# A one-pass K and V projection and a blockwise gate in an eight-core encoder layer

**Profile.** The page is one execution under the profiler, slowest core; times in us unless marked ns, Lnnn a source line. Parts: engine busy times, 40 slices in busy tenths (PEclk is TensorE's granted clock), DMA queues, the critical chain, the costliest instruction groups (busy, mean ns, idle before and its releaser), DMA issues.

```text
span 2170.8 us, 30858 instructions; the slowest of 8 cores (2160.8 to 2170.8 us)
## 1 busy us (share of the span) xinstructions
PE 1958.7 (90%) x11776; PEld 1023.2 (47%) x11776; DVE 972.7 (45%) x1197; ACT 727.4 (34%) x983; POOL 154.2 (7%) x272
## 2 busy tenths in 40 slices
PE   2679899998888888887899999999999999999991
PEld 0334445554223333333566664466664566644440
DVE  4433202144444444444366662166651266643666
ACT  3243002112777666665532220022220022233441
POOL 0000000000000000000100000000000000000002
PEclk9789899999999999999999999999999999999995
DMA  6466454445201222223954445444444454444313
GB/s 167 107 158 149 81 97 78 78 87 139 87 1 21 49 43 50 46 49 51 152 89 76 73 73 79 80 76 75 75 74 78 82 100 77 71 77 80 64 30 155
DMA packets 57023, 177.75 MB, mean 82 GB/s; under 512 B 9776, under 2 KB 10032, under 8 KB 56752
## 3 DMA queue, kind: packets, MB, share of 16 engines
q0 software_dynamic: 37296, 133.97, 36.6%
q1 hardware_dynamic: 19584, 41.82, 5.8%
HBM read 295.03 MB, written 8.39 MB: 140 GB/s over the span
## 4 chain that ended last, share of the span: by engine, by line
PE 80%; DVE 7%; issue 4%; ACT 3%; DMA 3%; SPq 2%; DVEq 0%; ACTq 0%; POOLq 0%
PE ps L336 80%; DVE big L342 4%; ACT big L339 3%; DVE big L354 2%; SPq L561 2%; DMA big<-xo 1%; DVE big L351 1%; DMA big<-invf 1%; DMA big<-wo 1%; DVE big L345 1%; DVEq L170 0%; DMA big<-xa 0%; ACT L339 0%; DMA big<-big 0%; DVE big L349 0%
## 5 line engine op out<-in xcount | busy, mean ns | idle before, releaser
L336 PE MATMUL ps<-big 128*128 128x342 bf16 (+3 forms) x11776 | 1958.7, 332 | 174.9 <-ACT big L339 88.7
L336 PEld LDWEIGHTS ps<-big 128*128 128x128 bf16 (+2 forms) x11776 | 1023.2, 98 | 1108.9 <-issue 446.5
L339 ACT ACTIVATE big<-big 128x1024 f32<-128x1024 f32 (+8 forms) x493 | 408.1, 847 | 1001.5 <-DVE big L342 774.5
L342 DVE TENSOR_TENSOR big<-big 128x342 f32<-128x342 f32 (+6 forms) x361 | 291.6, 810 | 180.7 <-ACT big L339 154.6
L345 DVE SCALAR_TENSOR_TENSOR big<-big 128x1024 f32<-128x1024 f32 (+2 forms) x226 | 254.2, 1125 | 210.8 <-ACT big L339 201.4
L342 DVE TENSOR_TENSOR big<-ps,big 128x1026 f32<-128x1026 f32 (+6 forms) x197 | 211.9, 1079 | 291.1 <-PE ps L336 229.9
L339 ACT ACTIVATE big<-ps 128x684 bf16<-128x684 f32 (+1 forms) x432 | 285.4, 704 | 160.1 <-PE ps L336 159.7
L342 DVE TENSOR_TENSOR big<-big,ps 128x342 f32<-128x342 f32 (+1 forms) x96 | 83.1, 866 | 212.2 <-PE ps L336 212.2
L339 ACT ACTIVATE big<-ps,big 128x512 bf16<-128x512 f32 x50 | 34.3, 686 | 202.2 <-PE ps L336 202.2
L403 POOL DMA_DIRECT2D big<-wup x88 | 46.5, 528 | 539.1 <-PE ps L336 513.2
L354 DVE COPY big<-ps 128x684 f32<-128x684 f32 x24 | 20.9, 871 | 109.7 <-PE ps L336 109.7
(11 more groups left out here) (26 smaller groups left out, 58.0 us busy)
## 6 DMA issues: line engine op xcount, KB each, us to landing
big<-wup POOLq DMA_DIRECT2D x88, 512.0 KB, 5.1
big<-wo POOLq DMA_DIRECT2D x48, 512.0 KB, 5.1
big<-xa SPq DMA_DIRECT2D x32, 512.0 KB, 6.9
big<-wdn POOLq DMA_DIRECT2D x32, 480.0 KB, 5.0
big<-xo SPq DMA_DIRECT2D x16, 512.0 KB, 7.5
big<-wk POOLq DMA_DIRECT2D x16, 512.0 KB, 8.3
big<-wv POOLq DMA_DIRECT2D x16, 512.0 KB, 11.8
big<-wg POOLq DMA_DIRECT2D x16, 512.0 KB, 5.4
```

Source lines behind the costliest of these rows:

```text
L336: P.op("pe", lambda e: e.matmul(out, lhsT=lhsT, rhs=rhs, start=start, stop=stop), reads=reads, writes=writes, inc=inc)
L339: P.op("act", lambda e: e.activation(out=out, in_=in_, func=func, **kw), reads=reads, writes=writes)
L342: P.op(en, lambda e: e.tensor_tensor(out=out, in0=a, in1=b, op=op), reads=reads, writes=writes)
```

**Old kernel.**

- time, median of 3 runs: 2173.14 us (2173.14 to 2176.59)
- profiled execution: its time: 2172.3 us
- its span, slowest core (all cores): 2170.8 us (2160.8 to 2170.8)
- PE, DVE, ACT, POOL busy: 1958.7, 972.7, 727.4, 154.2 us
- chain of waits: PE, DVE, issue, ACT, DMA, SPq: 80%, 7%, 4%, 3%, 3%, 2%
- granted TensorE clock, mean of each core: 0.971 to 0.976 of full speed

**Computes.**

```python
a = rms_norm(h, g_mix)
z = a @ w_in                                   # (B, S, 5120): q, k, v, gu, gv of 1024 each
q = apply_partial_rope(q, cos, sin)            # first 16 of each 64 dims rotated
k = apply_partial_rope(k, cos, sin)
attn_out = diff_attention(q, k, v, lam, lambda_init, g_subln)
gmlp_out = spatial_gating(gu, gv, ln_g, ln_b, w_spatial, b_spatial)
h = h + concat([attn_out, gmlp_out]) @ w_out
h = h + conv_glu_ffn(rms_norm(h, g_ffn), w_up, conv_w, conv_b, w_down)
gate = sigmoid(rms_norm(h, g_ple) @ w_ple_gate)     # 2048 x 2048
h = h + (p @ w_ple_up) * gate
return rms_norm(h, g_final)
```

**Modification.** K and V are projected in one pass over both halves: K tiles 2 to 7 stay in the six slots while the four blocks of x arrive one after the other; then comes the first half of V for all 16 token tiles, K tiles 0 and 1 for the four blocks, and the second half of V. The rotary tables are computed by DVE at full width (128 x 1024) from angles replicated on all partitions, three steps after each V tile, and multiplied by the norm there; the TensorE transposes and the angle work at the start are gone. Half of the scaling of each x piece moves from DVE to GpSimd. The K moves use six buffers of 512 columns. The spatial weights are loaded behind the last block of x, and their bias sum is issued later. The gate keeps all 16 weight tiles resident (ten more slots in memory that the MLP leaves) and runs over two blocks of 512 columns; the norm and the stores of the first block are issued inside the second.

```diff
-        WU += four(wk_d, 0, 4) + four(wv_d, 0, None) + four(wk_d, 4, 8) + four(wv_d, 1, None)
-        WU += four(wk_d, 0, 4) + four(wv_d, 0, None) + four(wk_d, 4, 8) + four(wv_d, 1, None)
+        WU += four(wk_d, 2, 8) + four(wv_d, 0, None) + four(wk_d, 0, 2) + four(wv_d, 1, None)
...
             tsc(dst[:, k1, c0:c0 + 512], xs[:, 1, :], gcols[:, 0, k1:k1 + 1], None, ALU.mult, None, [R_XS[s], cr["gcols"]],
-                [R_dst[8 + i]])
+                [R_dst[8 + i]], "pool")
...
-        def angles():
-            cpy(posf, posi, [cr["pos"]], [R_ang])
...
-        def rope_tables(t0, n, col0, rstd, R_r, R_t):
-
...
+        def table_steps(which, n, tabs, rstd, R_r, R_t):
...
+            P.dma("sp", lambda e: e.dma_start(out=pi, in_=pos_d[which]), P.new_dsem(), writes=[cr["pos"]])
+            yield
+            cpy(a, pi, [cr["pos"]], [R_ang])
+            tsc(a, a, invf, None, ALU.mult, None, [cr["invf"]], [R_ang])
+            yield
+            for tab, shift in zip(tabs, (math.pi / 2, 0.0)):
+                t = tab[:, 0:n]
+                tsc(k, a, shift, 1.0 / TWO_PI, ALU.add, ALU.mult, [], [R_ang])
+                cpy(ki, k, [], [R_ang])
+                yield
...
+                tt(k, k, t, ALU.add, [R_t], [R_ang])
+                yield
+                tsc(t, k, -math.pi, TWO_PI, ALU.is_lt, ALU.mult, [R_ang], [R_t])
+                tt(k, k, t, ALU.add, [R_t], [R_ang])
+                yield
+                tsc(k, k, -3.14159, 3.14159, ALU.max, ALU.min, [], [R_ang])
+                act(t, k, AF.Sin, [R_ang], [R_t])
+                yield
+                tt(t, t, rstd[:, 0:n], ALU.mult, R_r, [R_t])
+                yield
 
 
...
+        def tok_proj(items, epi, bankset, hook=None):
...
+        XB = [(xgb, R_xgb, 0, xrb, roth, R_roth, 1, 8), (xgb, R_xgb, 1, xrb, roth, R_roth, 1, 12),
+              (xga, R_xga, 0, xra, rown, R_rown, 0, 0), (xga, R_xga, 1, xra, rown, R_rown, 0, 4)]
+        x_src = [xo_d[bk, i] for bk in range(2) for i in range(8)] + [xa_d[bk, i] for bk in range(2) for i in range(8)]
+        x_src += [xh_d[i] for i in range(2)]
...
+        def next_x():
+            if x_src:
+                x_issue(x_src.pop(0))
+
+        def piece(blk, i):
+            xg, R, bk = XB[blk][0:3]
+            load_piece(bk * 512, xg, R[bk], blk % 2, i)
+            next_x()
...
+        def k_mm(t, blk, b):
+            if t not in kslots:
+                (kslots[t],) = take()
+            xg, R, bk, xr = XB[blk][0:4]
+            wt = V(kslots[t].o, BF16, 16, 128)
+            c0 = bk * 512
+            for kc in range(16):
+                pe(ps[:, b, :], wt[:, kc, :], xg[:, kc, c0:c0 + 512], kc == 0, kc == 15, [kslots[t].reg] + xr(c0, 512, kc), [Rb[b]], kc == 15)
+
...
+        def k_rest(t, blk, b):
+            bk, rstd, R_r, half = XB[blk][2], XB[blk][4], XB[blk][5], XB[blk][6]
+            i = kb()
+            tt(KB[i], ps[:, b, :], rstd[:, bk * 512:(bk + 1) * 512], ALU.mult, [Rb[b], R_r[bk]], [R_KB[i]])
+            move(KB[i], R_KB[i], DS_kb[i], rest_pieces(t - 2), 512, kT, R_kT[half], half * 1024 + bk * 512, [])
...
+        def k_rope(blk, b1, b2):
+            bk, half = XB[blk][2], XB[blk][6]
+            c, sn = (TO if half else (TC, TS))
+            R_t = R_tco if half else R_tca[0]
+            c, sn = c[:, bk * 512:(bk + 1) * 512], sn[:, bk * 512:(bk + 1) * 512]
+            tt(RT[0], ps[:, b1, :], c, ALU.mult, [Rb[b1], R_t], [R_RT[0]])
...
+            tt(RT[3], ps[:, b2, :], c, ALU.mult, [Rb[b2], R_t], [R_RT[3]])
+            for which, (p, q, op) in enumerate(((0, 2, ALU.subtract), (3, 1, ALU.add))):
+                i = kb()
+                tt(KB[i], RT[p], RT[q], op, [R_RT[p], R_RT[q]], [R_KB[i]])
+                move(KB[i], R_KB[i], DS_kb[i], rope_pieces(which), 512, kT, R_kT[half], half * 1024 + bk * 512, [])
+
+        def blk_norm(blk):
+            bk, rstd, R_r, T = XB[blk][2], XB[blk][4], XB[blk][5], XB[blk][7]
+            a = blk % 2
+            rstd_bcast(ACC[a][:, 0:512], R_ACC[a], 512, rstd[:, bk * 512:(bk + 1) * 512], R_r[bk], 6)
+            rstd_tok(ACC[a][:, 0:512], R_ACC[a], 4, T, R_rtok[T // 4], 7)
+
         pump(2)
-        for i in range(3):
-            x_issue(xo_d[0, i])
-        cload("pos", posi, pos_d)
+        for i in range(4):
+            next_x()
         cload("invf", invf, invf_d)
         cload("lamv", lamv, lamv_d)
         cload("gsub", gsubc, gsub_d)
-        oth_src = [xo_d[bk, i] for bk in range(2) for i in range(8)][3:] + own_src
-        angles()
...
+        kbank = [0]
+        for blk in range(4):
+            bl = []
+            nxt = list(range(8)) if blk < 3 else []
+
+            def more(n):
+                for _ in range(n):
+                    if nxt:
+                        piece(blk + 1, nxt.pop(0))
+
+            for t in range(2, 8):
+                b = kbank[0] % 6
+                kbank[0] += 1
+                bl.append((t, b))
+                k_mm(t, blk, b)
+                if blk == 3:
+                    release([kslots[t]])
+                if t == 3:
+                    more(2)
+                    blk_norm(blk)
+                    more(2)
+            if blk == 1:
+                lambdas()
+            if blk == 3:
+                cload("lncols", lncols, lncols_d)
+                cload("cw", cw, cw_d)
+                cload("wsT", wsTb, wsT_d, "pool")
+            for t, b in bl:
+                k_rest(t, blk, b)
+                more(1)
+            more(8)
...
+        def pre_steps():
+            load_halo(0, 0)
+            yield
+            load_halo(0, 1)
+            yield
+            yield
+            halo_norm()
+            yield
+            P.inherit(R_tco, R_XS)
+            P.inherit(R_ang, R_XS + R_SQ + R_ACC)
+            yield from table_steps(0, 1024, TO, roth, R_roth, R_tco)
+            yield from table_steps(1, NT, (TC, TS), rown, R_rown, R_tca[0])
+
+        steps = pre_steps()
+
+        def hook():
+            for _ in range(3):
+                next(steps, None)
+
+        vitems = [(xgb, xrb, t) for t in range(8)] + [(xga, xra, t) for t in range(8)]
         for hf_ in range(2):
             for t in range(8):
-                P.inherit(R_V[8 + t][hf_], early)
-        tok_proj(xgb, xrb, range(8), v_epi(0, 8, "act"), [6, 7], hook=own_hook)
-        for t in range(4, 8):
-            tile(t)
-            own_hook()
-        tok_proj(xgb, xrb, range(8), v_epi(1, 8, "act"), [6, 7], hook=own_hook)
-        while own_work:
-            own_hook()
+                P.inherit(R_V[8 + t][hf_], [R_lam])
+        tok_proj(vitems, v_epi(0), [6, 7], hook)
+        for _ in steps:
+            pass
+        for r in R_RT:
+            P.inherit(r, R_SQ + R_ACC)
+        for blk in range(4):
+            b1, b2 = ((0, 1), (2, 3), (4, 5))[blk % 3]
+            k_mm(0, blk, b1)
+            k_mm(1, blk, b2)
+            k_rope(blk, b1, b2)
+        release([kslots[0], kslots[1]])
+        tok_proj(vitems, v_epi(1), [6, 7])
...
+            if hf_ == 1:
+                spatial_bias()
+            tok_proj([(xga, xra, t) for t in range(9)], gv_epi(hf_), [6, 7])
...
+        for i in range(8):
+            sl = Slot(Z3 + 32832 + i * 4096 - 64)
+            P.inherit(sl.reg, R_act[0:15] + R_hg)
+            wfree.append(sl)
+        for i in range(2):
+            sl = Slot(Z4 + 20480 + i * 4096)
+            P.inherit(sl.reg, R_act[15:31])
+            wfree.append(sl)
+        pump()
+        wgs = take(16)
...
+        def blk_rstd(bk, b):
+            c0 = bk * 512
+            pe(ps[:, b, :], onesf, hac3[:, c0:c0 + 512], True, True, [R_hc[bk], R_c], [Rb[b]], True)
+            tsc(rffn[:, c0:c0 + 512], ps[:, b, :], 1.0 / D, EPS, ALU.mult, ALU.add, [Rb[b]], [R_rb[bk]])
+            lnexp(rffn[:, c0:c0 + 512], R_rb[bk])
...
+        def final(bk, j, en):
+            c0 = bk * 512
+            hd = h[:, j, c0:c0 + 512]
+            tt(hd, hd, rffn[:, c0:c0 + 512], ALU.mult, [R_rb[bk]], [R_hb[bk][j]], en)
+            P.dma("sp", lambda e: e.dma_start(out=y_d[j, :, c0:c0 + 512], in_=hd), DS_y[j % 4], reads=[R_hb[bk][j]])
...
+        def emit_a(bk, j, s, ga):
+            c0 = bk * 512
+            tt(gt[s], ps[:, ga, :], rffn[:, c0:c0 + 512], ALU.mult, [Rb[ga], R_rb[bk]], [R_gt[s]])
+            act(gt[s], gt[s], AF.Sigmoid, [], [R_gt[s]])
...
+        def emit_c(bk, j):
+
+            if j > 0:
+                ac = hac3[:, bk * 512:bk * 512 + 512]
+                tt(ac, ac, sqc[j % 2], ALU.add, [R_s2[j % 2]], [R_hc[bk]])
+
+        def emit_b(bk, j, s, pb_):
+            c0 = bk * 512
+            hd = h[:, j, c0:c0 + 512]
+            tt(gt[s], ps[:, pb_, :], gt[s], ALU.mult, [Rb[pb_]], [R_gt[s]])
+            tt(hd, hd, gt[s], ALU.add, [R_gt[s]], [R_hb[bk][j]])
+            if j == 0:
+                act(hac3[:, c0:c0 + 512], hd, AF.Square, [R_hb[bk][j]], [R_hc[bk]])
+            else:
+                act(sqc[j % 2], hd, AF.Square, [R_hb[bk][j]], [R_s2[j % 2]])
```

(186 more changed lines are left out.)

134 lines of the change are left out of this document (28 added, 106 removed).

**Predicted.** The prediction took TensorE to bound the kernel, with only its idle time at the two ends to win: 2173 - 59 (start) - 18 (end) = 2096 us, range 2070 to 2124 us.

**Outcome.** Change in run time: -2.7%.

The changed kernel takes 2115.09 us (median) against 2173.46 us in the same comparison: ratio 0.9727, 95% interval 0.9708 to 0.9746, 58 us less. The profiled execution took 2114.42 us, its slowest core 2112.9 us.

The account below looks back on a forecast made before the run.

Parts of the forecast that it names:

- the start: Projection of K and V: about 109 us lost to waits, transposes and clock; to end at 271 us, 59 us less.
- the end: After the gate: tail, norm, multiplications and stores to take 30 us instead of 48, 18 us less.
- only PE's idle time could be won: Whole kernel: PE is busy for 1958.7 of 2170.8 us, so only its idle time can be won.
- The first block of x: Start: complete at 38 us instead of 45.9, as the angles hold up ACT; K's six tiles then end at 133 us.
- Some 48 DVE operations: Rotary tables: operations of about 1 us each, expected to fit under 55 us of V.
- The way to the other side: Blocks of x at 45.9 us each, tables on DVE holding V up 22 us, slower gate giving back 18 us: 2208 us.

**Why the prediction was right in kind, and 19 us too hopeful.**

The forecast was 2096 us: 59 us from the start, 18 us from the end. Measured were 2115 us, 58 us less than before. The main cause is the one named, PE no longer standing still while K and V are projected: by the first tile behind them the median core was 45.9 us ahead (335.6 to 289.7 us), at the end of the MLP 41.6 us. Another 14 us come from the end: with the changed start and the old gate, gate and tail took 174 us instead of 160. The forecast held that only PE's idle time could be won; of the 58 us, 44 were idle time and 14 busy time, as 68 small matmuls went and the mean clock rose (0.973 to 0.983 on the slowest core).

**The first block of x was taken to be complete at 38 us, x then to come at 167 GB/s, and K's six tiles to end at 133 us.** Better than forecast. The first block was complete at 34.7 us, x came at 220 and 215 GB/s in the first two stretches of 54 us, and PE never waited again before 129.5 us. The first V tile was evicted at 126.18 us and takes 3.45 us, so the K tiles ended near 122.7 us. The 167 GB/s of the kernel before were not all that the DMA engines can do: they were busy for 0.66 of that stretch, and for 0.89 in the changed kernel. Which part of the change gave the faster stream (more pieces of x issued ahead, GpSimd's help in scaling, no angles) was not tried by itself; with the angles alone out of the way the kernel before had its first block at 33.4 us.

**Some 48 DVE operations of about 1 us for the tables were expected to fit under 55 us of V.** This step failed. The operations were sized well: 48 of them ran between 138.2 and 193.2 us, with 41.8 us of work. But each of the four tables (cosine and sine, for each half) ends in a Sin on ACT, issued between V's evictions, and Sin waits for DVE. ACT took its work in order, V had two PSUM banks, and so PE waited for evictions that waited for DVE. The changed kernel's ACT around the third and fourth Sin:

```profile
178.61 1.06 ACT L336 ACTIVATE big<-big 128x1026 f32<-128x1026 f32 x1 [9.88 <-DVE big L348]
179.57 1.25 ACT L336 ACTIVATE big<-ps,big 128x512 bf16<-128x512 f32 x2
190.85 1.06 ACT L336 ACTIVATE big<-big 128x1026 f32<-128x1026 f32 x1 [10.03 <-DVE big L348]
191.82 1.25 ACT L336 ACTIVATE big<-ps,big 128x512 bf16<-128x512 f32 x2
```

Right behind each Sin two evictions follow, one for each bank, and PE starts again at 180.38 and 192.63 us. The Trainium skill ("TensorE: Matmul & The Clock Gate", the table at its head) gives ScalarE's queue as strictly first in, first out; the trace agrees: ACT stood for 10 us ahead of a Sin while finished V tiles waited behind it. The pass took 77 us, 22 more than the same 16 tiles in the second pass: 15 us of waits (11.4 behind the four Sins and 3.8 for the norm of two extra token columns) and some 6 us more of busy time, at a mean granted clock of 0.91. With V's first pass in six banks, none of them the next that K tile 0 takes, and the same table work, the kernel took 2099.6 us, 15 us less. With six banks that included K tile 0's the wait came back as one of 10.3 us, for 2111 us. K and V thus ended near 283 us (the first u tile was evicted at 289.7 and takes 7), not at 271 as forecast: 10 us won on x and 22 lost on the tables. That the two partly cancel is luck; without the 10 us the kernel would have taken some 2125 us (an estimate: 2115 and 10), just past the stated range of 2070 to 2124 us. The way to the other side that the forecast had named put the same 22 us on V for the tables, but as DVE's time; the wait for DVE itself was harmless once the banks were free.

**The end was to give 18 us.** The tail did: from the last gate matmul to the end 30 us are left of 48. But the gate itself became 3.8 us longer (125.9 to 129.7), which was forecast as unchanged, so the end gave 14. On the slowest core two waits of 1.6 and 0.94 us stand around the norm sums in it, and the one sum that moved into the gate takes PE another 1.0 us; the kernel before has no wait there. The rest was not tried.

**What in the start gave the time.** The forecast put the loss down to x, the transposes and the clock, and the late first block to the angles that hold ACT. Each but the clock was changed by itself, and as they overlap they do not add up. In the kernel before, taking the table transposes away (with DVE's repeats and the rotation) gave 31 us and taking 32 K moves off the queue that loads x gave 16; moving the angle work behind the first block of x gave nothing (ratio 0.9996), because PE, with only three K tiles for a block, then waited 25 us instead of 14. In the changed kernel, going back to three tiles per block of x, with the same bytes and matmuls, brought the first tile behind V 28.7 us later; reading K's weights twice cost 10 us. So the order counts for more than the bytes saved: six tiles are 21 us of work, and a block of x took about that long to come (the fourth was complete at 103 us, 23 us per block after the first).

Open: the 4 us of the start's gain that are gone again by the end of the MLP (45.9 to 41.6 us). They are no scatter between cores: in the medians all six kernels with the changed start lose 4.1 to 4.9 us there, and the three variants of the kernel before 0.3 to 1.0. On the slowest core of the changed kernel PE waits 1.73 us at 371.2 us, where the bias sum of the spatial weights now stands behind the u tiles; the kernel before has no wait in that part. The rest was not traced to a cause, and no run was made for it.

**What to carry to other kernels.**

An operation that waits for another engine should not stand in the in-order queue that also empties PSUM, or PE needs banks to fill meanwhile: count those that it can fill while that queue is held up, and look also at who takes them next, since here 10 us merely moved on by one stage until the right banks were free. (Only the banks were varied here; moving the Sin was not tried.) While inputs stream in, give TensorE as much work per arriving block as the next block takes to arrive; without that, a first block that came 12 us sooner was worth nothing here. Small moves on the queue that issues the loads delay them by their issue time alone, 24 us for 35 moves here; with 32 moves on another queue the kernel took 16 us less.

**What the runs showed of the hardware beyond that.**

Short gaps spread over a stretch cost time a second time, as clock: with three K tiles per block, gaps of 0.3 to 3.8 us, 12 us in all, left 54 us with 156 matmuls of 0.269 us at a mean granted clock of 0.82, against 256 of 0.211 us at 1.00 without gaps (1.00 being 2.4 GHz, and 1.2 GHz the lower level). The slower matmuls cost 9 us beside the 12. GpSimd needed 1.74 us for the 128x512 scaling that took DVE 0.48 us in the kernel before; PE waited 4.6 us in all for it, in the first block, and never after.
